# Two-layer streaming encoder on one chip: projections cut into pieces between the key groups, and six working cores

**Profile.** One profiled execution on the slowest core, in us unless ns is written; L12 is line 12 of the kernel. 1 busy time (PEld: TensorE's weight loads), 2 busy tenths in 40 slices (PEclk: granted clock), 3 DMA queues, 4 the chain that ended last, 5 costly groups with the idle time before them and its releaser, 6 DMA issues. The chain is left out here.

```text
span 1164.6 us, 16189 instructions; the slowest of 8 cores (22.8 to 1164.6 us)
## 1 busy us (share of the span) xinstructions
PE 977.1 (84%) x5808; PEld 537.9 (46%) x5808; DVE 779.5 (67%) x1559; ACT 504.3 (43%) x958; POOL 321.9 (28%) x484
## 2 busy tenths in 40 slices
PE   4779878998999998587878888879999597997765
PEld 3544434444555555354545555434555233444542
DVE  3848867769888786677576555314666469996732
ACT  5727737861334342456544444313444352111732
POOL 1830014422544443133200000003333302423331
PEclk9989998999999999788999999889999798998869
DMA  6522113411000200333320123125433232111530
GB/s 198 174 72 64 46 55 100 154 55 37 10 10 10 82 1 1 118 97 100 112 92 24 55 78 112 64 88 200 129 94 102 84 100 82 37 48 60 149 93 20
DMA packets 52388, 93.27 MB, mean 80 GB/s; under 512 B 8400, under 2 KB 18128, under 8 KB 52048
## 3 DMA queue, kind: packets, MB, share of 16 engines
q1 hardware_dynamic: 51888, 92.11, 24.7%
q10 hardware_dynamic: 416, 0.09, 0.0%
HBM read 74.88 MB, written 17.30 MB: 79 GB/s over the span
## 5 line engine op out<-in xcount | busy, mean ns | idle before, releaser
L372 PE MATMUL PS<-W,H 128*128 128x512 f16 (+1 forms) x2856 | 638.8, 383 | 32.0 <-DVE U L1766 10.3
L372 PEld LDWEIGHTS PS<-W,H 128*128 128x128 f16 x2856 | 282.3, 100 | 355.7 <-issue 28.9
L1333 DVE TENSOR_SCALAR_CACHE_REDUCE KIT<-SC,cand,rank 128x384 bf16<-128x384 f32 (+4 forms) x155 | 149.0, 962 | 3.5
L344 ACT ACTIVATE W<-U,cols 128x512 f16<-128x512 f32 (+1 forms) x168 | 113.9, 709 | 16.4 <-DMA U<-w_chunks 11.2
L351 DVE SCALAR_TENSOR_TENSOR W<-U,cols,W 128x512 f16<-128x512 f32 (+1 forms) x124 | 102.8, 848 | 13.4 <-ACT W L344 13.3
L2325 PE MATMUL PS<-ident,KIT 128*128 128x128 f32 x352 | 65.9, 303 | 35.6 <-DVE U L2282 15.5
L2166 ACT ACTIVATE U<-PS 128x512 f16<-128x512 f32 (+3 forms) x112 | 55.3, 503 | 81.3 <-PE PS L2325 81.0
L2282 DVE SCALAR_TENSOR_TENSOR U<-PS,U 128x512 f16<-128x512 f32 (+3 forms) x112 | 63.0, 572 | 39.9 <-ACT U L2166 39.5
L1681 ACT ACTIVATE U<-PS 128x512 f32<-128x512 f32 x16 | 9.6, 597 | 159.9 <-PE PS L372 156.7
L1720 POOL TENSOR_TENSOR U<-U,cosT 128x1024 f32<-128x1024 f32 (+1 forms) x16 | 30.1, 1878 | 167.4 <-DVE U L1766 167.4
L1260 ACT ACTIVATE KIT<-SC,st 128x896 bf16<-128x896 f32 (+3 forms) x62 | 67.6, 1090 | 6.0 <-POOL st L1271 3.5
(11 more groups left out here) (189 smaller groups left out, 1289.8 us busy)
## 6 DMA issues: line engine op xcount, KB each, us to landing
U<-w_chunks SPq DMA_DIRECT2D x176, 256.0 KB, 3.1
U<-x_prompt SPq DMA_DIRECT2D x16, 512.0 KB, 4.4
h_spill<-U SPq DMA_DIRECT2D x8, 512.0 KB, 3.9
p_spill<-U SPq DMA_DIRECT2D x8, 512.0 KB, 4.8
U<-h_spill SPq DMA_DIRECT2D x8, 512.0 KB, 4.5
KIT<-p_spill SPq DMA_DIRECT2D x8, 512.0 KB, 5.4
U<-w_kvi SPq DMA_DIRECT2D x16, 164.0 KB, 4.4
q_spill<-U SPq DMA_DIRECT2D x9, 256.0 KB, 3.4
```

The source lines that it names most:

```text
L344: nc.scalar.activation(hi, stage, ACT.Copy, scale=gain).then_inc(S("whi"), 1)
L372: last = nc.tensor.matmul(b.ap[0:r, 0:w], H16[:, x, k, here], slot[:, y, k, 0:w], start=k == 0 and x + y == 0, stop=k == KT - 1 and x == 1)
L1333: nc.vector.tensor_scalar(MARKS[:, 0:length(t)], tile_scores(j), cand[:, j:j + 1].bitcast(f32), rank[:, j:j + 1], ALU.is_ge, ALU.add, accu ...
```

**Old kernel.**

| what | us |
|---|---|
| median of 3 runs | 1168.6 (1166.07 to 1170.98) |
| the profiled execution, its own time | 1169.17 |
| its span, core 0 | 1164.6 |
| TensorE busy on core 0 | 977.1 (84%) |
| VectorE / ScalarE / GpSimd busy | 779.5 / 504.3 / 321.9 |
| core 0: attention of layer 0 | about 475 to 782 |
| core 0: gates, keys, values of layer 1 | 782 to 925 |
| core 0: attention of layer 1 and end | 1079 to 1165 |

**Computes.**

```python
u = rms_norm(h, norm_g) @ w_in          # q, k, v, gate, indexer q/k/w, retention q, k, v, gate
attn = dsa_attention(q, q_idx, w_idx, k_all, v_all, k_idx_all, pos)   # the 256 best keys by the indexer
ret, r_new = retention(r_q, r_k, r_v, ret_state, pos)                 # chunkwise recurrent
mixed = concatenate([attn * silu(a_gate), rms_norm(ret) * silu(r_gate)])
h = h + mixed @ w_out
gate = sigmoid(rms_norm(h, ple_norm_g) @ ple_gate)
h = h + gate * (p @ ple_proj)
```

**Change tried.** Six cores work in place of four, and of the prompt's cores only core 0 keeps its tiles of layer 1. In stage 5 of layer 0 the parts of the finished tile are laid out over the slots of the next tile's groups: tables WIDE (16 slots, two groups for a head) and NARROW (8 slots), an output projection in four quarters of two k-steps; pp is made for the tile whose keys are being worked on, not for the one before. Every part is taken out through a TAKE; MT, T0 and T1 use bank 1, T1 of a narrow tile bank 7. Weight pieces are spread evenly over the groups, all their low parts are made by POOL. The SEL steps get another due group. In the end of the last tile bank 1 and bank 0 alternate, and the first two gate projections of the next stage are made there (ahead0, ahead1); that stage takes the tiles in the reverse order. SP walks the same list, five pieces ahead. In layer 1 (one group table AFTER or FIRST as before) pp0 of the last tile goes in front of MT and the two banks alternate. y_out0 now counts h_spill, y_out1 p_spill.

```diff
 ROLES = [
     (0, list(range(8)), [7]),
-    (1, list(range(7)), [5, 6]),
-    (4, list(range(5)), list(range(5))),
-    (5, [SAMPLE], [SAMPLE]),
+    (1, list(range(7)), [6]),
+    (4, list(range(6)), [5]),
+    (5, list(range(5)), [3, 4]),
+    (6, list(range(3)), [0, 1, 2]),
+    (2, [SAMPLE], [SAMPLE]),
...
-                return n >= shared_from and (n - shared_from) % 2 == 0
+                return n >= shared_from and (n - shared_from) % every == 0
...
-        def projection(layer, b, t, c, r):
+        def projection(layer, b, t, c, r, ks=range(KT)):
...
-            gate_order = [head] + [i for i in range(n_all) if i != head]
+            gate_order = [head] + [i for i in reversed(range(n_all)) if i != head]
...
-                            if s < n_all:
+                            if 0 < s < n_all:
                                 gate(s, 0)
                             if s >= 1:
                                 hidden(s - 1)
-                            if s < n_all:
+                            if 0 < s < n_all:
                                 gate(s, 1)
-                            else:
+                            elif s:
...
-            load_piece, high, low, low_pool, split_to, n_pieces = splitter(layer, loads[4], Q5[12:15] + [U[:, 12288 + 512 * j:12800 + 512 * j] for j in range(2)], shared_from=0)
+            load_piece, high, low, low_pool, split_to, n_pieces = splitter(layer, loads[4], Q5[12:15] + [U[:, 12288 + 512 * j:12800 + 512 * j] for j in range(2)], shared_from=0, every=1 if deferred else 2)
             OB = Ring(bank[0:1], ring_sems[0:1])
             BB = Ring(bank[1:2], ring_sems[1:2])
+            LB = Ring(bank[0:1], ring_sems[6:7])
+            TB = Ring(bank[7:8], ring_sems[7:8])
...
             if deferred:
-                AFTER = {0: ("MT",), 1: ("out0",), 2: ("out1",), 4: ("pp0",), 5: ("pp1", "NORM"), 6: ("T0", "T1")}
-                FIRST, LATE, LAST = {1: ("MT",), 2: ("out0",), 4: ("out1",), 5: ("pp0",), 6: ("pp1", "NORM"), 7: ("T0", "T1")}, {}, {}
+                TAIL = ("ahead0", "MT", "out0", "out1", "NORM", "ahead1", "T0", "T1")
+            else:
+                AFTER = {0: ("MT",), 1: ("out0",), 2: ("out1",), 3: ("NORM", "pp0"), 4: ("pp1",), 5: ("T0",), 6: ("T1",), 7: ("gate0",)}
+                FIRST = {1: ("MT",), 2: ("out0",), 3: ("pp0",), 4: ("out1",), 5: ("NORM", "pp1"), 6: ("T0",), 7: ("T1",)}
+                LATE, LAST = {0: ("gate0",), 2: ("gate1",)}, {0: ("gate1",)}
+                TAIL = ("pp0", "MT", "out0", "out1", "pp1", "NORM", "T0", "T1", "gate0", "gate1")
+
+
+            WIDE = [("MT", 0)] + [("out0", q) for q in range(4)] + [("out1", q) for q in range(4)] + \
+                [("pp0", 0), None, ("pp1", 0), ("NORM", 0), ("T0", 0), None, ("T1", 0)]
+            NARROW = [[("MT", 0)], [("out0", 0), ("out0", 1)], [("out0", 2), ("out0", 3)], [("out1", 0), ("out1", 1)],
+                      [("out1", 2), ("out1", 3)], [("pp0", 0)], [("pp1", 0), ("NORM", 0)], [("T0", 0), ("T1", 0)]]
+
+            def fillers_at(i, at):
+
+                steps = [WIDE[at]] if len(groups(ORDER[i])) == 2 else NARROW[at]
+                return [(name, i if name[:2] == "pp" else i - 1, q) for name, q in filter(None, steps) if i or name[:2] == "pp"]
...
-                    due = pairs.index((first_of[i - 1] + 1, 0)) + len(groups(ORDER[i - 1])) - 1
+                    opened = max(first_of[i] - LOGITS, 0)
+                    due = pairs.index((opened, len(groups(ORDER[work[opened][0]])) - 1)) - 3
...
+            def filler(name, u, q):
+                if name == "NORM":
+                    order.append((name, u))
+                    return
+                if name == "out1" and u == 0:
+                    weights_to(KT)
+                halved = name[:-1] == "out"
+                order.append((name, u, q) if halved else (name, u))
+                if not halved or q == 3:
+                    made.append(("TAKE", name, u))
...
-                weights_to(min(pieces_at(m + 1), (8, 24, n_pieces)[min(work[g][0], 2)] if n_own > 2 else n_pieces))
+                if deferred:
+                    begun, last = pairs.index((first_of[1], 0)), pairs.index((first_of[n_own - 1], 0))
+                    weights_to(KT * (m + 1) // begun if m < begun else KT + (n_pieces - KT) * (m + 1 - begun) // (last - begun))
+                else:
+                    weights_to(min(pieces_at(m + 1), (8, 24, n_pieces)[min(work[g][0], 2)] if n_own > 2 else n_pieces))
                 if len(late) > 1:
                     order.append(late.pop(0))
                 i, h = work[g]
                 if n == len(groups(ORDER[i])) - 1:
                     if h == turns5 - 1:
                         order.append(("MIX", i))
+                if deferred:
+                    for what in fillers_at(i, len(groups(ORDER[i])) * h + n):
+                        filler(*what)
...
+            in_tail, wide = 0, 0
             for turn in order:
                 kind = turn[0]
                 if kind == "QK":
                     g = turn[1]
-                    for c, _ in enumerate(spans(length(ORDER[work[g][0]]), 1024)):
+                    for c, (_, w) in enumerate(spans(length(ORDER[work[g][0]]), 1024)):
                         use["qk", g, c] = rS.next()
+                        if w > 512 and use["qk", g, c].freed is rS.sems[1][1]:
+                            wide = use["qk", g, c].n + 1
                 elif kind == "V" and turn[2] == 0 and work[turn[1]][1] == 0:
                     use["o", work[turn[1]][0]] = OB.next()
-                elif kind in ("P", "MT", "T0", "T1"):
+                elif kind == "P" or kind in ("MT", "T0", "T1") and turn[1] == n_own - 1:
                     use[turn] = rT.next()
-                elif kind[:-1] in ("out", "gate", "pp"):
+                elif deferred and kind == "T1" and len(groups(ORDER[turn[1] + 1])) == 1:
+                    use[turn] = TB.next()
+                elif kind in ("MT", "T0", "T1"):
                     use[turn] = BB.next()
+                elif kind[:-1] in ("out", "gate", "pp") and turn[2:] in ((), (0,)):
+
+                    use[turn[:2]] = (BB, LB)[in_tail % 2].next()
+                    in_tail += turn[1] == n_own - 1 and (kind[:2] != "pp" or not deferred)
...
+                    AHEAD_OF = 5
                     for i in range(min(2, n_own)):
                         hidden_in(i)
-                    for i, (first, last) in enumerate(((0, 8), (8, 24), (24, n_pieces))):
-                        for n in range(first, last):
-                            load_piece(sp, n)
-                        if i < 2 and 2 + i < n_own:
-                            tile_in(2 + i)
-                    for i in range(n_own):
-                        if 4 <= i + 2 < n_own:
-                            tile_in(i + 2)
-                        if i >= 1:
-                            hidden_out(i - 1)
-                            if i + 1 < n_own:
-                                hidden_in(i + 1)
+                    for n in range(AHEAD_OF):
+                        load_piece(sp, n)
+                    for what in order:
+                        if what[0] == "W" and what[1] + AHEAD_OF < n_pieces:
+                            load_piece(sp, what[1] + AHEAD_OF)
+                        elif what[0] == "MIX" and what[1] + 2 < n_own:
+                            tile_in(what[1] + 2)
+                        elif what[:2] == ("TAKE", "pp1") and deferred:
+                            spilled(what[2], "pp1", p_spill, PP, 1)
+                        elif what[:2] == ("TAKE", "out1") and deferred:
+                            spilled(what[2], "out1", h_spill, HR[what[2] % 2], 0)
+                        elif what[:2] == ("TAKE", "gate1"):
+                            hidden_out(what[2])
+                            if what[2] + 2 < n_own:
+                                hidden_in(what[2] + 2)
+                        elif what[0] == "NORM" and deferred and what[1] + 2 < n_own:
+                            hidden_in(what[1] + 2)
...
+                    def gate_ahead(j):
+
+                        t = tiles[gate_order[0]]
+                        for i in range(2):
+                            filled, freed = rS.sems[i]
+                            pe.wait_ge(freed, (rS.count - i + 1) // 2)
+                        for name in ("T0", "T1"):
+                            w = use[name, ORDER.index(t)]
+                            pe.wait_ge(w.freed, w.n + 1)
+                        for split, count in split_to(KT * (2 + j)):
+                            pe.wait_ge(S(split), count)
+                        b = first_use(0, 5 + j)
+                        projection(layer, b, t, 10 + j, P).then_inc(b.filled, 1)
```

More of the change, by code:

```diff
@@ L179, in y_landed @@
     def y_landed(layer, j, n=None):
[L181 to L182 removed]
+        uses = [n_all if not sampled else 1 - j, (owned[1] - j + 1) // 2]
         n = uses[layer] if n is None else n
[L184 removed]
```

(14 more changed lines are left out.)

93 lines of the change are left out of this document (44 added, 49 removed).

**Forecast.** Core 0 alone sets the time, with TensorE busiest but idle 47.5 of 261.6 us in seven attention tiles. 24.5 + 9 - 4 + 8.5 + 3.3 = 41.3 off 1168.6 gives 1127 us; own range 1112 to 1140, 8-in-10 range 1103 to 1150.

**After the run.** The kernel now needs 2.6% less time.

The changed kernel takes 1139.1 us (median of 4 runs) against 1169.6 us of the kernel before, measured beside it: ratio 0.9735, 95% interval 0.9696 to 0.9773. Run a second time without an edit it gave 1133.3 us and 0.9689 (0.9663 to 0.9715). In some executions a die's cores show a lower clock and the time is 1.5 to 4% longer; medians here are over all executions, ratios and intervals over the undisturbed ones. So the change makes the kernel 3% faster, some 30 to 37 us; the forecast was 41. The first median lies just inside the range that the prediction calls the forecast's own (1112 to 1140), the second well inside. The profiled execution of after took 1139.1 us, as the median, with a span of 1136.9 us: 27.7 us less than before's span.

What follows compares the result with a forecast made beforehand.

Steps and rivals of the forecast that it cites:

- rival A: VectorE's queue is the bound, so wide tiles save only low parts and the p_spill wait: 1143 us, chance 0.18.
- 1 and 2: Layer 0's seven later attention tiles: quartered projections and freed ring save 24.5 us idle, steadier clock 9 us busy time.
- the ring's wait: Key groups' transposes wait because MT, T0, T1 share their ring; 13.1 us was to fall to 2.
- The MIX wait: Values wait for VectorE to free the output bank; 14.6 us to 10, as selection no longer lies around MIX.
- 3. Low parts on GpSimd: Layer 0's last attention stage: VectorE loses 14 us, GpSimd gets 64; gain counted under quartered projections, which this makes possible.
- 4. The first tile: Layer 0's first attention tile: ScalarE waits for the first weight piece; 4 us lost, bounds 0 and 8.
- 5. The end: Attention stage's end into gate stage: two gate projections made ahead, first transposes wait less; 8.5 us gained, bounds 3 and 10.
- 6. Gate order and SP's walk: Gate stage's reversed tile order and SyncE's loads along it: no time gained or lost.
- 7. Layer 1's end: Core 0's one tile after last values: embedding product moved ahead, banks alternate, 3.3 us gained; norm's chain needs about 3.9.
- B: All waits are hidden, so idle and clock losses vanish almost wholly: 69 us saved, 1100 us, chance 0.12.
- C: A third working core on the die lowers core 0's clock until about 780 us: slower, 1182 us, chance 0.07.
- D: Quartered projections fail, outweighed by waits at MT and the first tile's weights: within 0.5% of before, chance 0.03.

Runs made afterwards that it cites:

- the repetition: The changed kernel run once more with nothing edited: 1133.3 us, ratio 0.9689 to the kernel before.
- the combination: Changed kernel with weight pieces begun later and spread to group 70, first five loaded before hidden states, late exponentials ahead of take-outs: 1122.8 us, 0.9588 of before.

**Why the prediction was right, and where not.**

The kernel is faster, inside the range and near the forecast. By the number alone rival A (1143 us) is nearer to the first median than the forecast is, so the stages have to tell. Point by point, from the profiled executions:

1 and 2. Quarters, rings and clock: 24.5 of idle and 9 of busy time forecast, 22.5 and 9.3 measured. The windows are 38.5 and 37.7 (41 and 39 forecast), 72.1 (68) and 81.5 (80). The sum was right, the reasons for it in part, and that it met so well is partly luck.

The step that failed is the largest term of the idle sum, the ring's wait of 13.1 us, let fall to 2: 11.1 us. The wait did leave the list, but the one ring put back costs only 1.6 us of idle time (0.3 against the repetition), since other waits shorten by nearly as much. The prediction took a wait of the list at its full length. The MIX wait fell to 10.9 us for 10 forecast, and its reason, the selection's place, is borne out: at the old places it is 16.1 us and the idle time 4.9 more. VectorE's 54.5 us wait had no price of its own in the sum; 38 us of it can come back and the stage loses 6.3, since a wait in an engine with time to spare costs nothing by itself.

Of 22.9 us of idle time by the later marks, the quarters undone bring back 6.3, the ring 1.6, the selection 4.9, and the pieces' places with half of the low parts on VectorE 4.8: 17.6, most of it; each of the four can be off by 1.3 us. The other 5.3 us are in moves that were not tried alone (take-outs one turn later, the embedding's products in their own tile) or in reversals that cost more together than one by one; that stays open. Of the clock only this can be said: with fewer pauses its busy time fell by 9, and the variants lie from 8 us below after to 4 above. That the fewer pauses are the cause of the 9 is not shown.

3. Low parts on GpSimd: 62.6 us busy for 64 forecast. "This makes part 1 possible" was wrong: half of them on VectorE costs 1 to 2 us of idle time in the seven tiles and 1.5 us in the first.

4. The first tile: 6.5 us lost, for 4 with bounds of 0 and 8. The mechanism was right (ScalarE at the first piece, 4.2 us) and the size was too small, for the pieces behind it cost 3 us as well: with them asked for first 19.6 us stay, with fewer of them in this tile 16.6. The last tile, 28.2 us for 26.4, has a wait that I had not seen, its late exponentials behind the take-outs: 2.1 us.

5. The end: 7.7 us for 8.5 by these marks, first transposes 7.0 us after the stage's start for 7.3. The gates ahead carry 6.1 of it. The other 1.6 were not taken apart: the embedding has left the end and the banks alternate there.

6. Gate order and SP's walk: nothing forecast. The gate stage took 2.5 us longer, 1.7 of it busy time at the lower clock, as shown below. Six variants with the new order take 105.0 to 105.6 us for 104.3 to 104.7 with the old one, so the order itself costs 1 us or less.

7. Layer 1's end: +3.3 forecast, and from its first values to the end 70.6 us for 68.4, so -2.2; the other eleven variants with this part of the change have 66.2 to 67.9, mean 67.4: +1.0. Before's own code with the new roles takes 68.0, so the gain is 0.6 to 1.0 of the 3.3. The step that failed here is the norm's chain of "about 3.9 us". In before it runs from the last add, at 1136.21, to the transposes at 1141.87, 5.7 us, and it did not wait for the two products. In after:

```profile
1105.73 0.69 DVE L2303 SCALAR_TENSOR_TENSOR U<-PS,U 128x512 f32<-128x512 f32 x1 [4.49 <-PE PS L373]
...
1108.86 0.90 DVE L352 SCALAR_TENSOR_TENSOR W<-U,cols,W 128x512 f16<-128x512 f32 x1 [2.44 <-ACT W L345]
1109.69 1.64 DVE L2309 TENSOR_SCALAR U<-U,st 128x1024 f32<-128x1024 f32 x1
...
1111.38 1.97 PE L2421 MATMUL PS<-ident,U 128*128 128x128 f32 x8 [3.97 <-DVE U L2309]
...
1114.81 13.33 PE L373 MATMUL PS<-W,H 128*128 128x512 f16 x48 [1.46 <-DVE H L392]
```

5.65 us again. Some 1.1 us of it is a low part of a weight piece on VectorE (L352), which stands ahead of the norm's last step (L2309): GpSimd had finished what that step needs at 1108.54. The products had lain beside this chain; taking one away only left a hole of 3.97 us. Behind it TensorE's granted clock is 0.50, its lower level, from 1111.38 to 1120.60: the eight transposes take 1.97 instead of 1.10 us and the 48 gate matmuls 13.33 instead of 10.7. The bank that alternates did its part (no pause between the two gates), and the clock took it back. The repetition has the same hole and 11.95 us for the 48.

The rivals. A fell: tiles 7 and 6 are shorter than forecast, with VectorE busy 31.6 us of 38.5 in tile 7, and the 16 low parts to which A gives 14 us cost at most 3.5 when half go back. B came true only for single waits. C fell: with a third core at work on the die until 779 us core 0's clock is 0.937 as before, and 1.00 in the combination's tile 7. The Trainium skill (TensorE: Matmul & The Clock Gate, Seeing it yourself) puts a die with three dense cores at 13/16. Core 0 of after holds no such level: of the 200 stretches of 5 us up to 1000 us, 165 are at 1.00 and one is at 0.81. But core 2's TensorE is busy for only 302 of its 779 us, so what a busier third core would do is not shown. D fell.

In one line: 41.3 forecast, less 1.7 (parts 1 and 2), 2.5 (first tile), 0.8 (end), 2.5 (gate stage), 5.5 (layer 1) and 0.6 (start and query stage): 27.7, the difference of the spans.

**What to carry to other kernels.**

Before a wait is counted as time to win, ask whether its engine has time to spare; undo each part alone, for waits that stand behind one another do not add. Place side work by its due time: eight pieces were due behind the 13th group, and asking for them in the first eight cost 6 us in a tile with no time to spare, 3 of them by their place behind other loads. Split a difference into busy and idle time of the bound engine before giving it to an edit. Between two groups of a serial chain, products that seem to be in the way may be its cover: time the chain itself from its first to its last row.

**What the runs showed of the hardware.**

The clock makes steps of 1 to 8 us between kernels that do the same work: 197.0 to 208.6 us of busy time for nearly the same instructions in the seven tiles, 205.0 in after and 200.1 where only the stage's end and the next one's start were edited. The gate stage from its first to its last transposes is about 107 us in six traces of the new order and 105 in six others, and nothing between 105.6 and 106.8. The six long ones all have a short stretch at 1.2 GHz some 10 us behind the first transposes (near 775 us in after), the others none; TensorE's busy time is 101.9 us in each of the six and 100.3 in each of the others. The window of that spot in after, and of the whole stretch in after (107.2 us) and with whole projections (105.2), 563 matmuls each:

```profile
775.00:780.00 5.00, 4.76 (x23) 2.84 (x24) 2.85 (x5) 2.37 (x4) 2.10 (x4) 0.66 1.04 411
```

```profile
765.50:872.70 107.20, 101.94 (x563) 57.02 (x564) 64.80 (x114) 44.63 (x90) 41.22 (x70) 0.98 0.40 132
```

```profile
771.40:876.60 105.20, 100.26 (x563) 56.29 (x564) 64.81 (x114) 44.45 (x90) 41.49 (x70) 1.00 0.41 137
```

TensorE is busy there in 4.76 of 5 us and had idled 1.67 us ten us earlier, so why the clock drops in one kernel and not in the other is not to be read from these rows. Whether the combination's 7.7 us of clock belong to its order, or would be lost again by any other edit, stays open as well.
